# A hybrid decoder trunk: half of the input x is loaded behind the first weights

### What is the reference?

```python
def rms_norm(x, g):
    xf = x.astype(jnp.float32)
    y = xf * lax.rsqrt(jnp.mean(xf * xf, axis=-1, keepdims=True) + EPS)
    return (y * g.astype(jnp.float32)).astype(x.dtype)

for l in range(DEPTH):
    h = rms_norm(x, norm_mix[l])
    x = x + hybrid_mixer(h, w_in[l], ...)      # z = h @ w_in, and so on
    h = rms_norm(x, norm_xattn[l])
    x = x + cross_attention(h, rms_norm(mem, norm_mem[l]), ...)
    h = rms_norm(x, norm_ffn[l])
    x = x + (swiglu(h, ...) if l % 2 == 0 else moe_swiglu(h, ...))
return rms_norm(x, norm_final)
```

### Which lines change?

The SyncE queue issues the first half of x, the 512 KB of weight piece 0, the second half of x, and the 512 KB of weight piece 1, where before both halves of x came first. On PE, turns 2 and 3 of layer 0 stand behind the 12 matmuls of piece 0, as they already do in layer 1. The orders of ACT and DVE are unchanged, and so is all that is computed.

```diff
--- before.py
+++ after.py
@@ -540,9 +540,12 @@
         @block.sync
         def _(sp):
 
-            for c in range(2):
+            def load_x(c):
+
                 cols_ = slice(c * 512, (c + 1) * 512)
                 sp.dma_start(x[:, :, cols_], t["x"][0, :, cols_].rearrange("(a p) d -> p a d", p=P)).then_inc(x_in[c], 16)
+
+            load_x(0)
 
             def load(l, k, half):
 
@@ -572,6 +575,8 @@
             for q, arrived in enumerate((first_in, full[0])):
                 sp.dma_start(raw_half(0, 0, "rows")[:, 2 * q:2 * q + 2, :], t["w_in"][0, 256 * q:256 * (q + 1), col:col + 512]
                              .rearrange("(k p) n -> p k n", p=P)).then_inc(arrived, 16)
+                if q == 0:
+                    load_x(1)
             for n in range(1, RAW):
                 load(0, n // 2, n % 2)
             sp.dma_start(xn[:, :, :], t["mem"][0].rearrange("(a p) d -> p a d", p=P)).then_inc(mem_in, 16)
@@ -865,9 +870,7 @@
                     turn("mix_t", x, 2 * half + 1)
 
                 turn_x(0)
-                if l == 0:
-                    turn_x(1)
-                rows_out(0, H, turn_name="mix_t", after=lambda p: turn_x(1) if l == 1 and p == 0 else None)
+                rows_out(0, H, turn_name="mix_t", after=lambda p: turn_x(1) if p == 0 else None)
                 if l == 0:
                     turn_vectors(0)
                 pe.wait_ge(L["diagonal"], past("diagonal") + TT)
```

### What does the profiler show before the change?

The page is one execution under the profiler, slowest core; times in us unless marked ns, Lnnn a source line. Parts: engine busy times, 40 slices in busy tenths (PEclk is TensorE's granted clock), DMA queues, the critical chain, the costliest instruction groups (busy, mean ns, idle before and its releaser), DMA issues.

```text
span 1992.9 us, 25078 instructions
## 1 busy us (share of the span) xinstructions
PE 1963.3 (99%) x9672; PEld 1638.0 (82%) x9672; DVE 1496.1 (75%) x1399; ACT 1282.3 (64%) x1232; POOL 38.1 (2%) x72
## 2 busy tenths in 40 slices
PE   8999999999999999999999999999999999999998
PEld 7978889888889888889778888888888888888886
DVE  5875675455455956674488898889989898898987
ACT  5557556454445567465577777777777777777776
POOL 2000000000000000000100000000000000000000
PEclk9999999999999999999999999999999999999999
DMA  7454555455555545555399999999999999999996
GB/s 235 153 169 137 188 182 170 137 181 190 177 167 159 169 148 169 176 179 183 130 397 373 362 364 363 356 381 349 369 365 357 380 352 366 367 349 380 351 369 238
DMA packets 197406, 527.61 MB, mean 265 GB/s; under 512 B 6080, under 2 KB 41112, under 8 KB 197288
## 3 DMA queue, kind: packets, MB, share of 16 engines
q1 hardware_dynamic: 194848, 520.12, 72.8%
q0 software_dynamic: 2000, 5.06, 0.8%
q10 hardware_dynamic: 440, 0.83, 0.1%
HBM read 523.88 MB, written 2.10 MB: 264 GB/s over the span
## 4 chain that ended last, share of the span: by engine, by line
PE 89%; DVE 5%; ACT 3%; issue 2%; DMA 0%; SPq 0%; DVEq 0%; ACTq 0%
PE psum L801 28%; PE psum L803 27%; PE psum L802 27%; DVE sb_wlo L1865 2%; ACT sb_whi L1396 1%; PE psum L1237 1%; PE psum L795 1%; PE psum L1043 1%; PE psum L1021 1%; DVE sb_qk L1992 1%; DMA sb_raw<-in_w_in_dram 0%; PE psum L1205 0%; PE psum L1219 0%; PE psum L1207 0%; PE psum L924 0%
## 5 line engine op out<-in xcount | busy, mean ns | idle before, releaser
L2337 DVE TENSOR_TENSOR sb_mlo<-sb_mraw,sb_mhi 128x2048 fp32r<-128x2048 f32 x337 | 770.0, 2291 | 103.8 <-ACT sb_mhi L1674 97.2
L1674 ACT ACTIVATE sb_mhi<-sb_mraw 128x2048 fp32r<-128x2048 f32 x337 | 645.9, 1919 | 263.9 <-PE psum L803 263.8
L1865 DVE TENSOR_TENSOR sb_wlo<-sb_raw,sb_whi 128x1024 fp32r<-128x1024 f32 (+1 forms) x310 | 374.0, 1209 | 339.6 <-ACT sb_whi L1396 336.7
L1396 ACT ACTIVATE sb_whi<-sb_raw 128x1024 fp32r<-128x1024 f32 (+1 forms) x310 | 322.6, 1046 | 337.7 <-PE psum L803 303.7
L801 PE MATMUL psum<-sb_mhi,sb_Bhi 128*128 128x512 f32 x896 | 358.3, 400 | 1.0 <-DVE sb_Blo L2362 0.9
L803 PE MATMUL psum<-sb_mhi,sb_Blo 128*128 128x512 f32 x896 | 353.5, 395 | 0.0
L802 PE MATMUL psum<-sb_mlo,sb_Bhi 128*128 128x512 f32 x896 | 353.4, 394 | 0.0
L801 PE MATMUL psum<-sb_whi,sb_Hhi 128*128 128x512 f32 (+1 forms) x704 | 279.1, 396 | 6.8 <-DVE sb_wlo L1865 4.5
L803 PE MATMUL psum<-sb_whi,sb_Hlo 128*128 128x512 f32 (+1 forms) x704 | 271.6, 386 | 0.0
L802 PE MATMUL psum<-sb_wlo,sb_Hhi 128*128 128x512 f32 (+1 forms) x704 | 271.4, 386 | 0.0
L801 PEld LDWEIGHTS psum<-sb_mhi,sb_Bhi 128*128 128x128 f32 x896 | 168.7, 188 | 42.4 <-DVE sb_mlo L2337 4.5
(11 more groups left out here) (328 smaller groups left out, 2291.4 us busy)
## 6 DMA issues: line engine op xcount, KB each, us to landing
sb_mraw<-in_moe_w_dram SPq DMA_DIRECT2D x170, 2048.0 KB, 8.8
sb_raw<-in_w_in_dram SPq DMA_DIRECT2D x63, 1024.0 KB, 5.0
sb_raw<-in_ffn_w_dram SPq DMA_DIRECT2D x30, 1024.0 KB, 5.0
sb_raw<-in_x_wkv_dram SPq DMA_DIRECT2D x16, 1024.0 KB, 5.3
sb_raw<-in_gla_proj_dram SPq DMA_DIRECT2D x8, 1024.0 KB, 5.1
sb_raw<-in_m_proj_dram SPq DMA_DIRECT2D x8, 1024.0 KB, 5.1
sb_raw<-in_w_out_dram SPq DMA_DIRECT2D x8, 1024.0 KB, 5.0
sb_raw<-in_x_wq_dram SPq DMA_DIRECT2D x8, 1024.0 KB, 5.2
```

Source lines behind the costliest of these rows:

```text
L1396: act.activation(split_piece(whi, k, p, kind, w)[0:rows], raw_piece(k, p, kind, w)[0:rows], ACT.Copy)\
L1674: act.activation(ring(n)[0], raw_part(n), ACT.Copy).then_inc(L["m_hi"], 1)
L1865: dve.tensor_tensor(split_piece(wlo, k, p, kind, w)[0:rows], raw_piece(k, p, kind, w)[0:rows], split_piece(whi, k, p, kind, w)[0:rows].bit ...
L2337: dve.tensor_tensor(lo, raw_part(n), hi.bitcast(F32), ALU.subtract).then_inc(L["m_lo"], 1)
```

### How fast was the old version?

| | |
|---|---|
| time, median of 3 runs | 1994.1 us (1992.73 to 1995.12) |
| the profiled execution's own time | 1994.67 us |
| span of the profiled execution | 1992.9 us |
| busy: PE, DVE, ACT | 1963.3 (99%), 1496.1 (75%), 1282.3 us (64%) |
| transfers of the SyncE queue | 520.12 MB |

### What was expected?

The prediction took ACT's queue, without slack from turn 2 to piece 3, to bound the start, and a gapless PE to carry the shift on. Sum: 1994.1 + 2.2 = 1996.3 us, range 1993.6 to 1999.0 us.

### What happened to the run time?

About level: a run takes 0.13% more time than it did.

The kernel with the change takes 1996.28 us (median of 20 runs, 1995.84 to 1998.91), against 1993.89 us for the kernel before (median of 20 runs, 1992.51 to 1995.49). The ratio is 1.0013, with a 95% interval of 1.0007 to 1.0019: slower by 2.4 us, which is small and clear of noise. The profiled execution after has a span of 1994.5 us, where that of before had 1992.9. This pair lies 1.6 us apart and not 2.4, as the profiled execution of before (1994.67 us) was 0.8 us longer than the median of its kernel.

A forecast was written before the change was run, and what follows sets the result against it.

The forecast's parts named there:

- the delay: ACT, layer 0: turns 2 and 3 come late, ACT loses 2.0 to 2.5 us, and piece 3 starts about 2.2 us late.
- the first weight piece would be split at about 7.1 us: ACT at piece 0: its transfer lands within 1.19 us of idle time; PE starts at about 9.6 instead of 10.82.
- the second weight piece would not move: ACT at piece 1: split at 11.77, released by its own transfer with the same bytes ahead, so its start stays.
- the first piece would end on PE at about 14.0: PE, piece 0: taking 4.41 us as before, it ends at about 14.0, with turns 2 and 3 behind it.
- turn 2 come to ACT at 14.7 to 15.2: ACT, behind piece 1: four transposes of 0.23 us and the hand-over put turn 2 there, against 12.73 before.
- the fourth piece would start on PE at about 23.9: PE, piece 3: ACT's queue runs without slack, so it starts about 2.2 us late, at about 23.9.
- the slow matmuls: PE: its new waits might bring back the slow matmuls of its start; slower by over 0.2%, chance 0.14.
- a shift would be carried to the end nearly one for one: PE from about 25 us on: no gaps, 15.00 of 15.00 us busy between 30 and 45 us.
- The strongest way to the other side: ACT makes up its wait in its own gaps, the 1.19 us early start holds through piece 3, time 1992.9 us.

### Why was the prediction right, and what it missed?

The kernel became 2.4 us slower (1993.89 to 1996.28 us), and the main cause is one wait. PE is TensorE here, ACT is ScalarE and DVE is VectorE. The change lets PE turn the second half of x only behind the 12 matmuls of the first weight piece. ACT, which works strictly in the order of its program, comes to those turns right behind the second weight piece; it now finds them missing and is idle for 2.48 us, where before it had no wait at all. It takes them at 14.96 us instead of 12.73, and every later step of its queue (third weight piece, sums of squares, fourth piece) is late by the same 2.23 us. With the turns put back in their old place and the new order of transfers kept, the kernel took 1994.03 us, 0.2 over the kernel before; with the new place of the turns alone it took 1997.41. With ACT's wait filled by 1.5 us of sums that it has to make anyway, PE's fourth weight piece started 0.43 us late instead of 2.23, with the transposes left in their new place. That last step is shown by the trace alone: the whole times of this kernel lie in two groups 2 us apart, one at the time before the change and one at the time after it.

The forecast was 1996.3 us, as 1994.1 for the kernel before and 2.2 for the delay. That it came within 0.02 us of the median is luck: over more runs the kernel before took 1993.89 us, 0.2 less than the sum starts from, and the difference was 2.4, 0.2 more. The mechanism and the size of the delay were right. Step by step:

- That the first weight piece would be split at about 7.1 us and multiplied from about 9.6: measured 7.25 and 9.78, against 8.29 and 10.82 before. Right, and worthless by itself, since PE still waits for ACT three pieces later (1.46 us idle ahead of the fourth piece, 0.87 before). It only softens the loss: with the turns in their new place and the old order of transfers the fourth piece started 3.27 us late.
- That the second weight piece would not move, as the same bytes stand ahead of it: it was split at 11.42 in the profiled execution, 0.35 us earlier than before. With the transfers alone changed it was split at 11.74, and with their old order and the turns alone moved at 11.56, so this is more likely the scatter of its landing than the order. It made no difference, as the wait for the turns came right behind it and ended at PE's pace.
- That the first piece would end on PE at about 14.0 and turn 2 come to ACT at 14.7 to 15.2: the transposes began at 14.32 and ACT took the turn at 14.96. The turn came in time by two misses that cancel: the 12 matmuls took 4.54 us and not 4.41, and four transposes took 0.45 us and not the 0.92 that the prediction read from the start of the kernel, where PE is slower.
- That the fourth piece would start on PE at about 23.9: 23.96. The prediction did not say that PE would also wait for the third piece (1.43 us at 19.52); this costs nothing more, because ACT's queue is late behind it anyway. Nor did the waits bring back the slow matmuls that the prediction named as the way to a larger loss: behind the new wait they start 0.23 us apart (19.83, 20.06, 20.29).
- That a shift would be carried to the end nearly one for one: it held exactly to 958 us (+2.23), and less so behind it. In the profiled execution 0.3 us went in the router stage of layer 1 and 0.3 in the experts, and its span grew by 1.6 us. The medians lie 2.4 us apart, as the profiled execution of the kernel before was 0.8 us longer than its median. This was the step that was taken too simply: nothing in the prediction reckoned with a stage in the middle of the kernel whose length differed by up to 1.6 us between the traced executions, two thirds of the whole effect.
- The strongest way to the other side was that ACT would make up its wait in gaps of its own. It has none: between 12.73 and the fourth piece its queue ran in 6.55 us before (12.73 to 19.28) and in 6.55 us after (14.96 to 21.51).

The Trainium skill, Perfetto Trace Analysis, section "Optimization Strategies" under "Optimizing DMA Performance", says that where the matmul engine is idle for other engines, those that block the critical path are to be worked on. This case agrees: with only the transfers changed PE began its first product 0.87 us earlier and its fourth weight piece 0.03, while 1.5 us of sums that ACT made earlier, in the kernel before, moved the small product behind the inverse norm, from which PE is busy nearly without a gap, by 1.37 us.

### What carries over to other kernels?

When a transfer is brought forward, ask which engine's queue sets the stage, not which engine starts first: here PE got its first weights a microsecond earlier and still waited for ACT later on. Work that is pushed behind a long batch on one engine is late for every engine that reads it in program order, and a few transposes worth a microsecond held up a queue for 2.2. The gap that such a reading finds is better filled with work that the waiting engine owes anyway: with 1.5 us of sums moved into it, the stage behind came 0.44 us late instead of 2.24, and 0.3 of the difference is PE, which came to the transposes earlier in that execution. An effect of this size is read from the start of the same instruction in two traces, ahead of any stage whose length scatters; the whole times, which spread over up to 3 us, show it less well.

### What did the runs show of the hardware?

The stage of the router in layer 1 has a length of its own in each execution. Its products come in short bursts with waits between, and the granted clock of TensorE falls there. Three timelines of PE, of the kernel before, of the changed kernel, and of the kernel before with 1.5 us of ACT's sums moved into ACT's wait for the second weight piece: 16 small products, 32 gathering products, and the first matmul of the first expert.

```profile
986.99 3.54 PE L1161 MATMUL psum<-sb_rw,sb_gqk 128*128 128x8 f32 x16 [0.84 <-ACT sb_gqk L1682]
...
993.53 5.60 PE L1188 MATMUL psum<-sb_cum,sb_xn 128*128 128x128 f32 x32 [1.03 <-DVEq L2332]
1000.02 0.49 PE L801 MATMUL psum<-sb_mhi,sb_Bhi 128*128 128x512 f32 x1 [0.89 <-DVE sb_Blo L2362]
```

```profile
989.27 3.22 PE L1164 MATMUL psum<-sb_rw,sb_gqk 128*128 128x8 f32 x16 [0.84 <-ACT sb_gqk L1685]
...
995.49 5.92 PE L1191 MATMUL psum<-sb_cum,sb_xn 128*128 128x128 f32 x32 [1.03 <-DVEq L2335]
1001.97 0.49 PE L806 MATMUL psum<-sb_mhi,sb_Bhi 128*128 128x512 f32 x1 [0.56 <-DVE sb_Blo L2365]
```

```profile
985.71 1.92 PE L1161 MATMUL psum<-sb_rw,sb_gqk 128*128 128x8 f32 x16 [0.84 <-ACT sb_gqk L1683]
...
990.64 6.12 PE L1188 MATMUL psum<-sb_cum,sb_xn 128*128 128x128 f32 x32 [1.03 <-DVEq L2333]
997.12 0.49 PE L801 MATMUL psum<-sb_mhi,sb_Bhi 128*128 128x512 f32 x1 [0.36 <-DVE sb_Blo L2363]
```

The same code takes 13.03, 12.70 and 11.41 us from the first of these rows to the last (for instance 1000.02 - 986.99), and its 16 products 3.54, 3.22 and 1.92 us. In the other three kernels it takes 13.04 us (transfers alone changed), 12.82 (turns alone) and 11.89 (the change, with the sums moved into ACT's wait). The clock granted in stretches of 5 us is the column PEclk; first the changed kernel, then the kernel before with its sums moved:

```profile
core 0: us, PE busy (x) PEld busy (x) DVE busy (x) ACT busy (x) POOL busy (x), PEclk, DMA share, GB/s
...
985.00:990.00 5.00, 4.16 (x34) 3.83 (x32) 2.20 (x9) 3.40 (x8) 4.07 (x4) 0.96 0.00 2
990.00:995.00 5.00, 2.78 (x17) 2.60 (x17) 1.96 (x12) 3.25 (x3) 0.00 (x0) 0.50 0.44 176
995.00:1000.00 5.00, 4.51 (x21) 4.51 (x22) 4.24 (x12) 2.77 (x3) 0.00 (x0) 0.51 0.48 138
```

```profile
core 0: us, PE busy (x) PEld busy (x) DVE busy (x) ACT busy (x) POOL busy (x), PEclk, DMA share, GB/s
...
985.00:990.00 5.00, 2.22 (x21) 2.07 (x21) 2.54 (x16) 4.24 (x5) 0.97 (x2) 0.86 0.15 59
990.00:995.00 5.00, 4.36 (x20) 4.36 (x21) 4.39 (x12) 2.62 (x3) 0.00 (x0) 0.50 0.69 226
995.00:1000.00 5.00, 4.64 (x26) 3.93 (x25) 3.70 (x4) 3.66 (x4) 0.00 (x0) 0.95 1.03 422
```

A stretch of 0.50 is all at 1.2 GHz and one of 1.00 all at 2.4; values between are means over a stretch in which the clock changed. In the changed kernel the first gathering products, from 995.49, ran at 0.51 until 1000; in the other kernel the clock was back at 0.95 in that stretch. The Trainium skill, TensorE: Matmul & The Clock Gate, Part 1, says of the kernels measured for it that the clock ratio in the gate's recorded events is half or full, never a value between. The traces agree as far as means over a stretch can show it: in stretches of 2 us from 984 us on, the kernel before reads 1.00, 0.75, then four times 0.50, then 0.69 and 1.00. The program of this stage is the same in all kernels here, and its length differs by 1.6 us between their executions.

This scatter is not far below the effect that was studied (2.4 us), and may be what splits the runs of the changed kernel with the sums moved into groups 2 us apart (five between 1993.54 and 1993.78 us, six between 1995.83 and 1996.59), and what spreads the kernel before over 3 us (1992.51 to 1995.49) while 19 of the 20 runs of the changed kernel lie within 0.7 (1995.84 to 1996.56). The mean granted clock of each run points that way. It is 0.996 or 0.997 in the five shorter runs and 0.995 in five of the six longer ones; in the changed kernel it is 0.996 or 0.997 in those 19 runs and 0.995 in the one of 1998.91 us. An estimate: a mean lower by 0.001 over 1994 us is 4 us at 1.2 instead of 2.4 GHz, in which a busy PE falls back by 2 us. Not every kernel follows it: of the kernel before with its sums moved, the two runs of the lowest clock (0.994) took 1993.19 and 1993.35 us, and the longest (1993.93) had 0.996. In which stage the clock differs is not shown, as only one execution of each kernel has a trace, and none of the upper group. It stays open.

Also seen, at the start of the kernel: eight transposes took 1.97 us at 5.00 us, the first work of PE but for one small product, and 1.04 us at 14.32, behind a batch of matmuls. With the transfers alone changed the second eight ran at 8.17, ahead of that batch, and took 1.97 us as well. The matmuls of the first weight piece, too, start 0.43 us apart at first (10.34, 10.77, 11.20) and 0.22 to 0.24 apart from 13.62 on in the changed kernel, though the column of the granted clock stands at 1.00 from 0 to 16 us there. Why it does is not shown. In the kernel before with its sums moved the column does follow: the matmuls start 0.23 us apart from 11.27, 0.43 apart from 12.80 to 15.37 and 0.23 apart again from 16.05, and the clock reads 1.00 from 10 to 12 us, 0.50 from 13 to 15, and 1.00 from 16. So a spacing of 0.43 us goes with the lower level there, and at the very start of an execution the spacing of the matmuls is the better witness.
